# Attention scores over zero-padded queries, one exp per 1024 columns, and two units ahead

### What is the reference?

```python
def attend(q, k, v, scale):            # no mask
    s = einsum('bqhgd,bkhd->bhgqk', q * scale, k)
    return einsum('bhgqk,bkhd->bqhgd', softmax(s), v)

# differential: 4 heads, two score maps each over 32 features, values of 64
o1 = attend(q[..., 0, :], k[..., 0, :], v, 32 ** -0.5)
o2 = attend(q[..., 1, :], k[..., 1, :], v, 32 ** -0.5)
o_diff = rmsnorm(o1 - lam * o2, g) * (1.0 - lam_init)
# grouped: 4 query heads on 2 key heads, 64 features, values of 64
o_gqa = attend(gq, gk, gv, 64 ** -0.5)
# latent: 4 heads, 96 features, values of 64
o_mla = attend(mq, mk, mv, 96 ** -0.5)
```

### What was edited?

The queries of the differential and the grouped heads are written into zeroed arrays, each head's features on its own partitions, with zeros on all others; the keys of four score maps (two heads) or of two key heads stand together on 128 partitions. A score matmul then runs over all 128 rows, and the zeros select the head. The latent heads keep their 96 rows. The transposes of the input projection take 128 columns at a time, so they are half as many, and their evictions go by partition groups (four copies in place of one for the differential queries, two for the grouped). GpSimd zeroes the 24 KB per partition of query arrays in each layer.

Attention goes by units of 1024 score columns in two neighbouring banks, with one exp each: two key tiles x 512 queries in S, two heads x two key tiles x 256 queries in P. Three sets of banks and three exp buffers rotate, and TensorE issues the scores of unit n before the output matmuls of unit n - 2. In P the two score maps of a differential head come out of one unit, and the end of its normalisation comes three items later in place of one.

```diff
-    dqT = ao([128, 4, 1024], BF16)
-    dkT = ao([128, 4, 1536], BF16)
-    gqT = ao([128, 4, 1024], BF16)
-    gkT = ao([128, 2, 1536], BF16)
+    dqT = ao([128, 2, 4, 1024], BF16)
+    gqT = ao([128, 4, 1024], BF16)
+    dkT = ao([128, 2, 1536], BF16)
+    gkT = ao([128, 1536], BF16)
+    pTa = [carve(SS_OFF + i * 2048, [128, 1024], BF16) for i in range(3)]
+    qz = carve(0, [128, 6144], F32)
...
+        pool.memset(qz, 0.0).then_inc(pr_g.s, pr_g.up("qz", *K))
...
-        for j in range(8):
-            ins = pe.transpose(psb(4)[0:64, j * 128:(j + 1) * 128], p["qk"][:, j * 64:(j + 1) * 64], ident[:, :])
+        for j in range(4):
+            ins = pe.transpose(psb(4)[:, j * 128:(j + 1) * 128], p["qk"][:, j * 128:(j + 1) * 128], ident[:, :])
...
-        act.copy(dqT[0:64, :, tc_], psb(4)[0:64, 0:512].rearrange("p (h t) -> p h t", h=4)).then_inc(ip_a.s, ip_a.up())
-        act.copy(dkT[0:64, :, kc_], psb(4)[0:64, 512:1024].rearrange("p (h t) -> p h t", h=4)).then_inc(
+        for r in range(4):
+            pr_ = slice(32 * r, 32 * r + 32)
+            act.copy(dqT[pr_, :, r, tc_], psb(4)[pr_, 0:256].rearrange("p (h t) -> p h t", h=2)).then_inc(ip_a.s, ip_a.up())
+        act.copy(dkT[:, :, kc_], psb(4)[:, 256:512].rearrange("p (h t) -> p h t", h=2)).then_inc(
...
-        dve.tensor_copy(gqT[0:64, :, tc_], psb(5)[0:64, 0:512].rearrange("p (h t) -> p h t", h=4)).then_inc(ip_v.s, ip_v.up())
+        for a in range(2):
+            pr_ = slice(64 * a, 64 * a + 64)
+            dve.tensor_copy(gqT[pr_, 2 * a:2 * a + 2, tc_], psb(5)[pr_, 0:256].rearrange("p (h t) -> p h t", h=2)).then_inc(
+                ip_v.s, ip_v.up())
...
+    def att_qk(it, v, kt, w):
+        kc, qc = slice(kt * 128, (kt + 1) * 128), slice(it["q0"], it["q0"] + w)
+        if it["kind"] == "d":
+            return dkT[:, v // 4, kc], dqT[:, v // 4, v % 4, qc]
+        if it["kind"] == "g":
+            return gkT[:, kc], gqT[:, v, qc]
+        return mkT[0:96, v, kc], mqT[0:96, v, qc]
+    SET = (0, 4, 6)
+    def att_blocks(J, it, k):
+        if J["past"]:
+            return [(it["vs"][0], 2 * k + e, e * 512, 512, 0) for e in range(2)]
+        return [(v, it["kt0"] + e, (2 * a + e) * 256, 256, 2 * a) for a, v in enumerate(it["vs"]) for e in range(2)]
...
     def pe_att(J, l):
+        for n in range(N + 2):
+            if n < N:
+                it = items[n // nu]
+                if n >= 3:
+                    pe.wait_ge(at_a.s, at_a.at("exp", *K, n - 3))
+                for v, kt, c, w, _ in att_blocks(J, it, n % nu):
+                    kk, qq = att_qk(it, v, kt, w)
+                    ins = pe.matmul(ps2(SET[n % 3])[:, c:c + w], lhsT=kk, rhs=qq, start=True, stop=True)
+                ins.then_inc(at_p.s, at_p.up("qk", *K, n))
+            if n >= 2:
+                m, k = (n - 2) // nu, (n - 2) % nu
+                it = items[m]
+                if k == 0 and m >= 2:
+                    pe.wait_ge(at_v.s, at_v.at("out", *K, m - 2))
+                pe.wait_ge(at_a.s, at_a.at("exp", *K, n - 2))
+                for b, (v, kt, c, w, s0) in enumerate(att_blocks(J, it, k)):
+                    for s_ in range(w // 128):
+                        ins = pe.matmul(psf(2 + m % 2)[:, (s0 + s_) * 65:(s0 + s_ + 1) * 65],
+                                        lhsT=pTa[(n - 2) % 3][:, c + s_ * 128:c + (s_ + 1) * 128], rhs=att_v(it, v, kt),
+                                        start=(k == 0 and b == 0 and s_ == 0), stop=(k == nu - 1 and b % 2 == 1),
+                                        skip_group_check=True)
+                ins.then_inc(at_p.s, at_p.up("pv", *K, n - 2))
+    def att_lag(J):
+        return 1 if J["past"] else 3
     def act_att(J, l):
+        for n in range(len(items) * nu):
+            act.wait_ge(at_p.s, at_p.at("qk", *K, n))
+            if n >= 3:
+                act.wait_ge(at_p.s, at_p.at("pv", *K, n - 3))
+            act.activation(out=pTa[n % 3], in_=ps2(SET[n % 3]), func=AF.Exp, scale=SCALE[items[n // nu]["kind"]]).then_inc(
+                at_a.s, at_a.up("exp", *K, n))
...
```

More of the change, by code:

```diff
@@ L108, in sb, with ps2 @@
         return nc.alloc_sbuf_tensor(name, list(shape), dt)
-    PS = [nc.alloc_psum_tensor(f"ps{b}", [128, 512], F32) for b in range(8)]
+    PS = nc.alloc_psum_tensor("ps", [128, 8, 512], F32)
     def psf(b):
-        return PS[b][:, :]
+        return PS[:, b, :]
     def psb(b):
-        return PS[b][:, :].bitcast(BF16)
+        return PS[:, b, :].bitcast(BF16)
+    def ps2(b):
+        return PS[:, b:b + 2, :].rearrange("p b n -> p (b n)")
     ARENA_BYTES = 104 * 1024
@@ L1090, in act_ip_ev @@
             act.wait_ge(ip_v.s, ip_v.at("red", *K, t - 1))
-        act.activation(out=sqs[:, 0:256], in_=psf(1)[:, 256:512], func=AF.Square, scale=0.125).then_inc(
+        act.activation(out=sqs[:, 0:256].rearrange("p (b a d) -> p a b d", b=2, a=2), in_=psf(1)[:, 256:512].rearrange(
+            "p (a b d) -> p a b d", a=2, b=2), func=AF.Square, scale=0.125).then_inc(
             ip_a.s, ip_a.up("bank", 1, *K, t))
@@ L1153, in dve_ip_ev @@
             dve.wait_ge(ip_v.s, ip_v.at("norm", *K, t - 2))
-        dve.tensor_tensor(out=p["gx"][:, 0:256].rearrange("p (h d) -> p h d", h=4),
-                          in0=psf(1)[:, 256:512].rearrange("p (h d) -> p h d", h=4),
-                          in1=gq_g[:, :].unsqueeze(1).to_broadcast([128, 4, 64]), op=ALU.mult).then_inc(
+        dve.tensor_tensor(out=p["gx"][:, 0:256].rearrange("p (b a d) -> p a b d", b=2, a=2),
+                          in0=psf(1)[:, 256:512].rearrange("p (a b d) -> p a b d", a=2, b=2),
+                          in1=gq_g[:, :].unsqueeze(1).unsqueeze(1).to_broadcast([128, 2, 2, 64]), op=ALU.mult).then_inc(
             ip_v.s, ip_v.up("bank", 1, *K, t))
@@ L1229, in pe_ip_T @@
             pe.wait_ge(ip_a.s, ip_a.at("pTe", *K, 3))
-        for j in range(6):
-            pe.transpose(psb(5)[0:64, j * 128:(j + 1) * 128], p["gqk"][:, j * 64:(j + 1) * 64], ident[:, :])
+        for j in range(3):
+            pe.transpose(psb(5)[:, j * 128:(j + 1) * 128], p["gqk"][:, j * 128:(j + 1) * 128], ident[:, :])
         for j in range(2):
-            ins = pe.transpose(psb(5)[:, (6 + j) * 128:(7 + j) * 128], p["uu"][:, j * 128:(j + 1) * 128], ident[:, :])
+            ins = pe.transpose(psb(5)[:, (3 + j) * 128:(4 + j) * 128], p["uu"][:, j * 128:(j + 1) * 128], ident[:, :])
         ins.then_inc(ip_p.s, ip_p.up("T23", *K, t))
@@ L1260, in dve_ip_T @@
         dve.wait_ge(ip_p.s, ip_p.at("T23", *K, t))
-        dve.tensor_copy(gqT[0:64, :, tc_], psb(5)[0:64, 0:512].rearrange("p (h t) -> p h t", h=4)).then_inc(ip_v.s, ip_v.up())
-        dve.tensor_copy(gkT[0:64, :, kc_], psb(5)[0:64, 512:768].rearrange("p (h t) -> p h t", h=2)).then_inc(ip_v.s, ip_v.up())
+        if t == 0:
+            dve.wait_ge(pr_g.s, pr_g.at("qz", *K))
+        for a in range(2):
+            pr_ = slice(64 * a, 64 * a + 64)
+            dve.tensor_copy(gqT[pr_, 2 * a:2 * a + 2, tc_], psb(5)[pr_, 0:256].rearrange("p (h t) -> p h t", h=2)).then_inc(
+                ip_v.s, ip_v.up())
+        dve.tensor_copy(gkT[:, kc_], psb(5)[:, 256:384]).then_inc(ip_v.s, ip_v.up())
         if t == 0 and J["past"]:
             dve.wait_ge(ip_p.s, ip_p.at("pT6", *K, 3))
-        dve.tensor_copy(uT[:, :, tc_], psb(5)[:, 768:1024].rearrange("p (k t) -> p k t", k=2)).then_inc(
+        dve.tensor_copy(uT[:, :, tc_], psb(5)[:, 384:640].rearrange("p (k t) -> p k t", k=2)).then_inc(
             ip_v.s, ip_v.up("T23e", *K, t))
@@ L1379, in pe_past @@
             pe.wait_ge(ip_a.s, ip_a.at("pTe", *K, kt - 1))
-        for j in range(4):
-            pe.transpose(psb(5)[0:64, j * 128:(j + 1) * 128], cs_[:, j * 64:(j + 1) * 64], ident[:, :])
         for j in range(2):
-            pe.transpose(psb(5)[0:64, (4 + j) * 128:(5 + j) * 128], cs_[:, 512 + j * 64:512 + (j + 1) * 64], ident[:, :])
+            pe.transpose(psb(5)[:, j * 128:(j + 1) * 128], cs_[:, j * 128:(j + 1) * 128], ident[:, :])
+        pe.transpose(psb(5)[:, 256:384], cs_[:, 512:640], ident[:, :])
         pe.transpose(psb(5)[:, 768:896], cs_[:, 768:896], ident[:, :]).then_inc(ip_p.s, ip_p.up("pT", *K, kt))
@@ L1403, in act_past @@
         act.wait_ge(ip_v.s, ip_v.at("pTe", *K, kt))
-        act.copy(dkT[0:64, :, kc_], psb(5)[0:64, 0:512].rearrange("p (h t) -> p h t", h=4)).then_inc(
+        act.copy(dkT[:, :, kc_], psb(5)[:, 0:256].rearrange("p (h t) -> p h t", h=2)).then_inc(
             ip_a.s, ip_a.up("pTe", *K, kt))
@@ L1429, in dve_past @@
         dve.tensor_copy(p["cT"][:, 256:384], psb(5)[:, 768:896]).then_inc(ip_v.s, ip_v.up("pcT", *K, kt))
-        dve.tensor_copy(gkT[0:64, :, kc_], psb(5)[0:64, 512:768].rearrange("p (h t) -> p h t", h=2)).then_inc(
+        dve.tensor_copy(gkT[:, kc_], psb(5)[:, 256:384]).then_inc(
             ip_v.s, ip_v.up("pTe", *K, kt))
@@ L1514, in att_items @@
     def att_items(J, l):
[L1515 to L1531, removed]
@@ L1533, in att_dims @@
-    def att_dims(J):
```

(125 more changed lines are left out.)

8 lines of the change are left out of this document (2 added, 6 removed).

### What did one profiled run look like?

One profiled execution on the slowest core, in us unless ns is written; L12 is line 12 of the kernel. 1 busy time (PEld: TensorE's weight loads), 2 busy tenths in 40 slices (PEclk: granted clock), 3 DMA queues, 4 the chain that ended last, 5 costly groups with the idle time before them and its releaser, 6 DMA issues.

```text
span 3500.7 us, 45858 instructions; the slowest of 8 cores (3433.3 to 3500.7 us)
## 1 busy us (share of the span) xinstructions
PE 2419.8 (69%) x14243; PEld 1315.9 (38%) x14334; DVE 1290.9 (37%) x3183; ACT 1161.4 (33%) x2493; POOL 224.3 (6%) x294
## 2 busy tenths in 40 slices
PE   0423376666897766659946699976679956996557
PEld 0212133333376423323843333334335833333226
DVE  4766464443123544422226411005311256104312
ACT  2232234325201342343023466651521023660411
POOL 1323100000000000001000000000010010000010
PEclk9656586569998855789977655556878977555789
DMA  4758610223762003155640000021184410004385
GB/s 59 132 110 145 170 33 12 73 58 44 91 79 50 28 7 97 38 68 71 93 127 4 1 1 1 1 56 66 21 98 61 76 18 1 1 1 121 42 96 91
DMA packets 241884, 205.08 MB, mean 59 GB/s; under 512 B 44754, under 2 KB 216210, under 8 KB 241652
## 3 DMA queue, kind: packets, MB, share of 16 engines
q0 software_dynamic: 174784, 120.20, 25.8%
q1 hardware_dynamic: 57028, 81.02, 7.0%
q10 hardware_dynamic: 9840, 0.92, 0.2%
HBM read 291.31 MB, written 31.00 MB: 92 GB/s over the span
## 4 chain that ended last, share of the span: by engine, by line
PE 58%; DMA 14%; DVE 11%; issue 8%; ACT 6%; POOL 1%; ACTq 1%; SPq 1%; DVEq 1%; POOLq 0%
PE ps L2028 11%; PE ps L2016 10%; PE ps L1550 9%; PE ps L1561 7%; PE ps L1065 6%; DMA arena<-mlp_w 6%; DMA arena<-ssm_scr_f 4%; PE ps L1928 3%; PE ps L1700 3%; DMA ssm_scr_f<-x_sb 1%; PE ps L1022 1%; ACT pT L1579 1%; PE ps L1723 1%; DMA arena<-w_ada 1%; PE ps L1750 1%
## 5 line engine op out<-in xcount | busy, mean ns | idle before, releaser
L2016 PE MATMUL ps<-hT,arena 128*128 128x512 bf16 x1757 | 445.7, 417 | 134.1 <-DMA arena<-mlp_w 117.1
L1579 ACT ACTIVATE pT<-ps 128x512 bf16<-128x512 f32 (+1 forms) x832 | 437.8, 531 | 224.2 <-PE ps L1550 214.2
L1550 PE MATMUL ps<-arena 32*128 32x512 bf16 (+5 forms) x832 | 446.9, 538 | 5.2 <-ACT arena L1356 5.2
L1561 PE MATMUL ps<-arena,pT 128*128 128x65 bf16 x2816 | 288.0, 235 | 83.1 <-ACT pT L1579 58.7
L2016 PEld LDWEIGHTS ps<-hT,arena 128*128 128x128 bf16 x1792 | 186.3, 105 | 392.4 <-issue 258.0
L1561 PEld LDWEIGHTS ps<-arena,pT 128*128 128x128 bf16 x2816 | 176.1, 116 | 412.6 <-issue 412.5
L2028 PE MATMUL ps<-arena 128*128 128x256 bf16 x2688 | 299.8, 276 | 7.9 <-DVE arena L2053 6.3
L2028 PEld LDWEIGHTS ps<-arena 128*128 128x128 bf16 x2688 | 265.4, 99 | 43.3 <-issue 10.1
L2053 DVE TENSOR_TENSOR arena<-pT 128x512 bf16<-128x512 bf16 x224 | 95.2, 425 | 502.2 <-ACT pT L2042 502.2
L2042 ACT ACTIVATE pT<-ps 128x512 bf16<-128x512 f32 x224 | 133.7, 597 | 437.0 <-PE ps L2016 437.0
L1065 PE MATMUL ps<-arena,hT 128*128 128x512 bf16 (+1 forms) x992 | 241.4, 407 | 7.1 <-issue 7.0
(11 more groups left out here) (294 smaller groups left out, 3037.1 us busy)
## 6 DMA issues: line engine op xcount, KB each, us to landing
arena<-mlp_w POOLq DMA_DIRECT2D x64, 512.0 KB, 6.7
arena<-w_ada POOLq DMA_DIRECT2D x24, 1024.0 KB, 16.2
arena<-mlp_w POOLq DMA_DIRECT2D x12, 2048.0 KB, 24.3
arena<-ssm_scr_b SPq DMA_DIRECT2D x16, 1024.0 KB, 7.7
arena<-ssm_scr_f SPq DMA_DIRECT2D x16, 1024.0 KB, 11.8
arena<-w_in POOLq DMA_DIRECT2D x4, 2832.0 KB, 19.7
ssm_scr_b<-x_sb SPq DMA_DIRECT2D x16, 512.0 KB, 8.0
ssm_scr_f<-x_sb SPq DMA_DIRECT2D x16, 512.0 KB, 9.8
```

The source lines that it names most:

```text
L1550: pe.matmul(psf(n % 2)[:, 0:qb], lhsT=it["Kt"][it["r0"]:it["r1"], it["kh"], kt * 128:(kt + 1) * 128], rhs=it["Q"][it["r0"]:it["r1"], it["h ...
L1561: ins = pe.matmul(psf(2 + m % 2)[:, s_ * 65:(s_ + 1) * 65], lhsT=pT[:, (n - 1) % 2, s_ * 128:(s_ + 1) * 128], rhs=it["V"][:, kt, it["vh"], ...
L1579: act.activation(out=pT[:, n % 2, 0:qb], in_=psf(n % 2)[:, 0:qb], func=AF.Exp, scale=it["scale"]).then_inc(at_a.s, at_a.up("exp", *K, n))
L2016: ins = pe.matmul(psf(n % 4), lhsT=w1b[jb % 2][:, kc, hc * 128:(hc + 1) * 128], rhs=hT[:, kc, tb * 512:(tb + 1) * 512], start=(kc == 0), s ...
```

### What were the times without the change?

| | before |
|---|---|
| median of 3 runs | 3521.11 us (3514.35 to 3597.37) |
| profiled execution, its time and the span of its slowest core | 3501.71 us, 3500.7 us |
| PE busy | 2419.8 us (69%) |
| DVE busy | 1290.9 us (37%) |
| ACT busy | 1161.4 us (33%) |
| POOL busy | 224.3 us (6%) |
| mean granted clock of the slowest core | 0.726 |

### What did the forecast say?

It took ScalarE to bound the denoising stages, and TensorE's and VectorE's needs the context stages, once full height raised the clock. 3521 - 205 - 75 + 10 = 3251 us; predicted 3250, range 3190 to 3440.

### What happened to the run time?

The kernel now needs 8.5% less time.

| | before | after |
|---|---|---|
| ratio of after to before, 95% interval | | 0.915 [0.9076, 0.9224] |
| medians | 3517.73 us of 4 runs | 3235.89 us of 4 runs |
| profiled execution, span of its slowest core | 3501.71 us, 3500.7 us | 3189.42 us, 3188.4 us |
| mean granted clock of that core | 0.726 | 0.805 |

It is faster by 8.5%.

The account below looks back on a forecast made before the run.

Parts of the forecast that it names:

- Full height gets the clock raised: Denoising attention: scores over all 128 rows raise TensorE's clock, halving its work for 1024 columns from 1.78 to 0.89 us.
- The 96-row heads mostly keep it: Latent heads of the denoising job: assumed without proof to mostly keep the raised clock.
- ScalarE then sets the pace, 1.07 us a unit: Denoising attention: ScalarE becomes the bound, 1.07 us per 1024 columns; stages take 205 and 103 us, giving back 205.
- The step that extended the exp to 1024 columns: ScalarE's exp in attention: 383 ns for 256 columns and 597 for 512 extend to 1.03 us for 1024.
- If the clock stays, TensorE has the same columns to stream, the denoising stages stay, and the kernel takes 3440 us: Denoising attention, clock staying at 0.50: no gain there, only the context job gains; 3440 us, no chance of its own.
- In the context job the look-ahead brings the stages from 103 to 65 us: Context attention: units two ahead cut each stage to TensorE's and VectorE's need, some 65 us; two stages give back 75.
- Smaller evictions in the input projection cost 10 us: Input projection: smaller evictions and a memset add 10 us, mostly hidden.

### Why was the prediction right on the time, and wrong on where a third of the gain came from?

The time forecast was 3250 us, and the kernel takes 0.915 of before, 3189 and 3205 us undisturbed: right in direction and nearly in size. The main cause is the attention of four stages, 717 us before and 390 after. With the score matmuls put back to 32 and 64 rows and all else changed, the kernel took 3308 to 3315 us, 0.9458 of before, and this tells the parts of the 327 us apart:

| part of the attention | before | changed, narrow scores | changed |
|---|---|---|---|
| two context stages | 204 us | 114 us | 114 us |
| denoising, differential and grouped heads | 391 us, clock 0.50 | 325 us, clock 0.50 | 210 us, clock 1.00 |
| denoising, latent heads (96 rows) | 122 us, clock 0.50 | 67 us, clock 1.00 | 66 us, clock 1.00 |

So about two thirds of the gain come with the wider units and their schedule, and one third, some 110 us, needs the full height. Taken the other way, full height on the old schedule alone gave 0.9736, some 90 us. The prediction had the context stages and the full height; of the denoising gain it did not see the 66 us that the differential and grouped heads gain at the old clock, and it put the latent heads' 55 us down to the full height.

- *Full height gets the clock raised.* Right, and shown in both directions. On the new schedule the differential heads run at a granted clock of 1.00 (2.4 GHz) with 128 rows and at 0.50 (1.2 GHz) with 32, although TensorE is then occupied for 40.00 of 40 us. On the old schedule full height raised it to 1.00 with TensorE busy for 26.99 of 40 us.
- *The 96-row heads mostly keep it.* The clock was as forecast (1.00), but not because full height came before. It hangs on the schedule: on the old one, with full height before them, they fell to 0.50; on the new one they rose to 1.00 even after 32- and 64-row heads at 0.50.
- *ScalarE then sets the pace, 1.07 us a unit.* The bound was right: ScalarE was busy for 10.00 of 10 us in the latent heads. The size was off: units are 0.92 us apart at best and 0.96 on average, since neighbouring exps overlap, so the denoising stages gave 237 us and not 205. The step that extended the exp to 1024 columns holds for one alone: 1023 ns measured against 1030. The Trainium skill, "ScalarE: Activation LUTs", section "Step-by-step: what each stage is for", has 0.833 ns per element and lane; the rows agree, 0.836 from 256 to 512 columns (383 and 597 ns) and 0.832 from 512 to 1024.
- *If the clock stays, TensorE has the same columns to stream, the denoising stages stay, and the kernel takes 3440 us* (3456 by its own terms, 3521 - 75 + 10). This is the step that failed. With narrow scores the differential and grouped heads stayed at 0.50, and they fell from 391 to 325 us. A busy share of 99% was read as a stream without loss, and it was not: the columns of a unit of 1024 scores (2 x 512 + 8 x 65 = 1544) need 1.29 us at 1.2 GHz, an estimate from the count; two steps of 512 before took 1.80 us, such a unit 1.52. What goes beyond the columns halves, 0.51 to 0.23 us, as the changes between narrow scores and full-height output matmuls do: from start to start each change lost 0.09 to 0.19 us in both kernels. With narrow scores and TensorE one unit ahead in place of two it took 1.52 us as well, so the width did it and not the look-ahead. Full height takes away some of this loss too (0.25 us from eight output matmuls to the next scores, at 2.4 GHz, where their columns need 0.22), so not all of its 115 us in these heads are the clock's. At 1.29 us their 216 units would take 278 us, an estimate; at least the way from there to 210 is the clock's.
- *In the context job the look-ahead brings the stages from 103 to 65 us.* The size was near (57 us; 90 us gained and not 75), the cause was wrong. With TensorE one unit ahead in place of two the stages stayed at 57 us, and with narrow scores at a clock of 0.50 too. With the end of the differential heads' normalisation put back to one item later they took 66 and 67. What is left of the gain, 37 of 46 us, is by subtraction that of the wide units of two heads: the engines work in fewer and wider instructions (VectorE's are 136 in the stage in place of 206), and TensorE is busy for 40.15 us with narrow scores where it was for 70.23 at the same clock. One exp per unit is no part of it (57 us with two). Pairs of heads were not put back by themselves, so this cause is argued and not shown.
- *Smaller evictions in the input projection cost 10 us.* Right, if a little high: on the core that was the slowest before, the projection's matmuls run over 118.1, 117.0, 125.0 and 126.1 us in the four layers, where they ran over 114.6, 115.8, 122.7 and 123.1; 10.0 us more. On the other seven cores it is 3 to 9 us.

The two errors on the gains pointed the same way, 32 and 15 us too little, and the time came out 45 to 61 us below the forecast.

Of the smaller parts, each put back alone: a second unit of look-ahead is worth 41 us in the denoising stages (211 and 106 us without it), and only where the clock is high; the merged exp 15 us (194 and 97 us with two exps of 512 columns).

### What carries over to other kernels?

An engine that is busy for 99% of a stretch may still lose a quarter of it between instructions (here 0.51 of 1.80 us): hold its time per step against the columns it streams before calling it the floor, and if the two differ, look at the starts for the place of the loss and make the step wider. Where TensorE sits at the low clock under matmuls that fill part of the array, zero rows that cost no columns can raise it, and then look for the next bound, here ScalarE. Of a change that does several things at once, put back each by itself: full height and the look-ahead were worth much in the denoising job and nothing, on the new schedule, in the context job. And read what is left by stretches of one clock: of the 121 us that the schedule gained in the denoising job without full height, 55 came in the heads whose clock rose.

### What did the runs show of the hardware that was not expected?

- TensorE occupied without a gap (40.00 of 40 us) stayed at a granted clock of 0.50 with 32- and 64-row scores, and ran at 1.00 with less (26.99 of 40 us) at full height, though the added rows multiply zeros.
- The same 96-row heads were granted 0.50 or 1.00 by the schedule around them: 0.50 in steps of 512 columns, also right after full-height heads at 1.00, and 1.00 in units of 1024, also right after narrow heads at 0.50.
- At a granted clock of 0.50 each change between a 32-row score matmul and full-height output matmuls lost 0.09 to 0.19 us of TensorE's time, whether one score matmul stood there or two. From output matmuls to 96-row scores nothing was lost (0.19 us, where the columns need 0.22).
- Exps issued back to back come closer than one takes alone: 0.92 us apart for 1024 columns against 1.02, and 0.51 for 512 against 0.60.
